# A signal for each page group's placed probabilities, and two waits instead of one before a chunk's value products

### What is the reference?

```python
def mla_sample_attend(q_lat, q_pe, ckv_past, kpe_past, ckv_new, kpe_new):
    s_past = (jnp.einsum('bqhc,bkc->bhqk', q_lat, ckv_past).astype(F32)
              + jnp.einsum('bqhr,bkr->bhqk', q_pe, kpe_past).astype(F32))
    ...
    p = jax.nn.softmax(jnp.concatenate([s_past, s_new], -1) * MLA_SCALE, -1).astype(ckv_past.dtype)
    return (jnp.einsum('bhqk,bkc->bqhc', p[..., :P], ckv_past)
            + jnp.einsum('bhqk,bkc->bqhc', p[..., P:], ckv_new))
```

### Which lines change?

ACT signals `pexpT_ready` after the fourth copy of a chunk as well as after the eighth, so the count rises by two a chunk. PE no longer waits once for all copies before the products: it waits ahead of the first product of each of the two groups, for that group's count. The wait of DVE at line 2107 names the same copies as before with the doubled count. The claim of the bank now stands ahead of the wait. Nothing else changes: the same instructions in the same order on every engine.

```diff
@@ PE, value products @@
                     v = c - 1
-                    pe.wait_ge(pexpT_ready, v + 1)
                     pv = claim(pe, ("pv", v), (groups_used, 2 * v + 2), pinned=6 + v % 2)
                     for i in range(2 * GP):
                         values, _ = page_slot(2 * v + i // GP)
                         t, g = i % GP, i % 4
+                        if t == 0:
+                            pe.wait_ge(pexpT_ready, 2 * v + i // GP + 1)
                         mm = pe.matmul(pv[g * QB:(g + 1) * QB, 0:KV], pexpT[:, v % 2, i * QB:(i + 1) * QB],
                                        values[:, t * KV:(t + 1) * KV], start=(i < 4), stop=(i >= 2 * GP - 4))
@@ DVE @@
                     if v >= 2:
-                        dve.wait_ge(pexpT_ready, v - 1)
+                        dve.wait_ge(pexpT_ready, 2 * (v - 1))
                     dve.transpose(pturn[0:TWO, v % 2, :], pexp[0:TWO, v % 2, 0:GC]).then_inc(probs_turned, 1)
@@ ACT @@
                         ins = act.activation(dst, src, ACT.Copy)
-                ins.then_inc(pexpT_ready, 1)
+                    ins.then_inc(pexpT_ready, 1)
                 if c % 2:
```

### What did one profiled run look like?

How to read it: one execution, slowest core, us unless ns; L and a number is a source line. 1 busy time by engine, 2 the same in 40 slices (tenths; PEclk the granted TensorE clock), 3 DMA queues, 4 the chain that set the end, 5 groups by cost and what they waited for, 6 DMA issues and landing times.

```text
span 2203.0 us, 35103 instructions
## 1 busy us (share of the span) xinstructions
PE 1995.9 (91%) x13348; PEld 1763.4 (80%) x13348; DVE 1141.7 (52%) x1857; ACT 780.4 (35%) x1440; POOL 536.6 (24%) x601
## 2 busy tenths in 40 slices
PE   7999988899999999999898688794999999999993
PEld 6888778877899999998644544584999999999992
DVE  4356374572333233242344388413766766776674
ACT  2344452331222122120134023204555555555552
POOL 0100101010033023200300134002644553463362
PEclk9999988887999999999898599897999999999996
DMA  8422200061233424042700457405967977886783
GB/s 209 129 58 58 60 1 4 1 185 31 66 87 82 120 67 130 14 122 66 278 20 20 153 209 298 154 1 177 301 201 216 302 219 214 250 267 194 231 232 129
DMA packets 323791, 305.96 MB, mean 139 GB/s; under 512 B 20557, under 2 KB 306656, under 8 KB 319552
## 3 DMA queue, kind: packets, MB, share of 16 engines
q1 hardware_dynamic: 305044, 225.73, 35.0%
q0 software_dynamic: 18640, 78.72, 10.4%
HBM read 276.42 MB, written 28.14 MB: 138 GB/s over the span
## 4 chain that ended last, share of the span: by engine, by line
PE 62%; issue 22%; DVE 7%; POOL 4%; ACT 3%; DMA 3%; SPq 0%; POOLq 0%; ACTq 0%; DVEq 0%
PE bank L1471 15%; PE bank L582 15%; PE bank L1467 7%; PE bank L1466 2%; POOL actL L2823 2%; PE bank L1375 1%; PE bank L875 1%; ACT memv L2650 1%; PE bank L887 1%; POOL actH L2820 1%; PE bank L1358 1%; PE bank L1077 1%; PE bank L1079 1%; PE bank L1081 1%; PE bank L1262 1%
## 5 line engine op out<-in xcount | busy, mean ns | idle before, releaser
L1471 PE MATMUL bank<-eh,ex_high 128*128 128x352 f32 x1232 | 353.2, 357 | 0.0
L582 PE MATMUL bank<-hT,w_ring 128*128 128x260 f32 x1440 | 327.7, 389 | 1.4 <-DVE hT L2130 0.8
L1467 PE MATMUL bank<-eh,gu_pair_low 128*128 128x176 f32 x1408 | 319.9, 248 | 0.0
L582 PEld LDWEIGHTS bank<-hT,w_ring 128*128 128x128 f32 x1440 | 277.1, 193 | 47.5 <-issue 3.4
L1467 PEld LDWEIGHTS bank<-eh,gu_pair_low 128*128 128x128 f32 x1408 | 265.4, 192 | 0.0
L2229 DVE TENSOR_TENSOR gu_pair_low<-gu_pair,ex_high 128x1024 fp32r<-128x1024 f32 x176 | 216.4, 1234 | 48.1 <-ACT ex_high L2701 48.1
L1471 PEld LDWEIGHTS bank<-eh,ex_high 128*128 128x128 f32 x1232 | 233.6, 190 | 0.0
L2701 ACT ACTIVATE ex_high<-gu_pair 128x1024 fp32r<-128x1024 f32 x176 | 179.4, 1049 | 33.1 <-DMA gu_pair<-in_we_up 27.7
L2295 ACT ACTIVATE arena<-bank 128x512 f32<-128x512 f32 (+4 forms) x176 | 76.7, 455 | 309.8 <-PE bank L582 124.6
L1471 PE MATMUL bank<-eact,ex_high 128*128 128x352 f32 x640 | 180.3, 355 | 0.0
L1467 PE MATMUL bank<-eact,down_pair_low 128*128 128x176 f32 x704 | 162.7, 246 | 0.0
(11 more groups left out here) (510 smaller groups left out, 3663.8 us busy)
## 6 DMA issues: line engine op xcount, KB each, us to landing
down_pair<-in_we_down SPq DMA_DIRECT2D x32, 1408.0 KB, 12.9
gu_pair<-in_we_gate SPq DMA_DIRECT2D x40, 1024.0 KB, 9.1
gu_pair<-in_we_up SPq DMA_DIRECT2D x40, 1024.0 KB, 7.9
w_ring<-in_w_in_a SPq DMA_DIRECT2D x26, 512.0 KB, 4.0
w_ring<-in_w_gate SPq DMA_DIRECT2D x22, 512.0 KB, 3.8
w_ring<-in_w_up SPq DMA_DIRECT2D x22, 512.0 KB, 3.9
arena<-in_w_down SPq DMA_DIRECT2D x16, 704.0 KB, 5.5
slots<-arena POOLq DMA_DIRECT2D x4, 2560.0 KB, 19.1
```

Of the source, the lines that this page charges most:

```text
L582: mm = pe.matmul(out[i][:, 0:hi - lo], w_ring[:, s, kt, :], rhs[:, kt, lo:hi], start=(kt == 0), stop=(kt == KT - 1))
L1467: mm = pe.matmul(out[:, 0:SLOTS], low, x[:, 0, :], start=False, stop=False)
L1471: mm = pe.matmul(out[:, 0:2 * SLOTS], top, x.rearrange("p a b -> p (a b)"), start=False, stop=last)
```

### How long did it take before?

| what | value |
|---|---|
| time, median of 3 runs | 2202.15 us |
| the three runs | 2198.89, 2202.15, 2206.69 us |
| span of the profiled execution | 2203.0 us |
| PE busy in it | 1995.9 us (91%) |
| DVE busy | 1141.7 us (52%) |
| ACT busy | 780.4 us (35%) |
| POOL busy | 536.6 us (24%) |
| mean granted clock of TensorE | 0.933 of full speed |

### Did it help?

New time over old: 0.9944, so faster.

The changed kernel takes 2192.88 us (median of 8 runs, 2184.38 to 2196.89), the kernel before 2203.22 on the same chips (8 runs, 2197.88 to 2213.11). The ratio is 0.9944 with an interval of 0.9922 to 0.9965, so the change is faster by 0.35 to 0.78%, some 8 to 17 us; the forecast was 2191.3. The profiled spans are 2203.0 and 2192.1, 10.9 apart. All lines from 1376 on are one higher than before (1375 is now 1376, 2078 is 2079); the order of the instructions on every engine is the same.

A forecast was written before the change was run, and what follows sets the result against it. No engine is full, so the stage is a loop of handovers between DVE, ACT and PE. Terms sum to 11.01 us, less 0.2: 10.8 off the median 2202.15 gives 2191.3 us, range 2185 to 2198.

The forecast's parts named there:

- first turn: First loop turn, from 1280.00: DVE stands 1.39 us at line 2078, so the whole 0.86 us is gained.
- six odd turns: Turns c = 3 to 13: products end 0.86 us earlier, 0.18 of DVE's idle at line 2073 stays; 0.86 each.
- six even turns: Turns c = 4 to 14: DVE gives only its gaps at 2078 and 2098, 0.44 us each; ends 0 and 0.86.
- turn of chunk 14: At 1404.47 PE had idled only 0.26 us before the products; they move up 0.26 to 0.44, taken as 0.44.
- last chunk: Copies from 1409.21: first half starts 1.05 us earlier, second follows without a gap, so the end moves by 1.05.
- second waits: PE's added wait before the second half costs where its signal is already set: 0.2 us in all, 1.6 at worst.
- All let through: Behind the stage (o projection, router, experts): all of the stage's gain reaches the end of the span, 10.8 us.
- clock rival: Stage end: clock stays at the upper level, 1.7 to 5.9 us more gained, 2185.4 to 2189.6; chance 0.1.
- Only the odd turns gaining: Even turns: DVE's two gaps do not close, sum loses 2.64 us, leaving 8.2 gained, 2194.0; chance 0.15.
- no effect: Products on PE: first half starts no earlier, held for another reason; 0 gain, 2202; chance 0.07, including later stages taking most back.
- Pages did not come late: Rival at line 2049: page loads land late, spare time falls from 0.63 to 0.38 us; slower, 2209; chance 0.03.
- The clock did not fall inside the loop: Rival in the loop: clock falls in each of 13 chunks, 1.71 us each, 22 less 11 gained, 2213; chance 0.01.

The follow-up runs named there:

- ten-copy pair: First copy of each half made twice, ten copies a chunk instead of eight: in the kernel before 2223.05 us, in the changed kernel 2189.12 us.
- one-wait pair: Changed kernel with PE waiting for both signals before the first product: wait behind the bank's claim 2204.93 us, ahead of it 2203.36 us.
- more DVE work: Two more small DVE instructions in the tail of a sample: in the kernel before 2205.56 us, in the changed kernel 2193.43 us.
- the bias on ACT and the shorter tail: Changed kernel with the exponential's bias made on ACT and the tail's reciprocal and scaling once behind the loop: 2188.57 us, ratio 0.9921.

### Why was the prediction right, step by step?

The forecast lay 1.6 us below the median and its mechanism held. That the two numbers lie so close is luck in part: the timed runs leave the gain anywhere between 8 and 17 us, and in the profiles errors cancel, as shown below. The stage by its terms, predicted and measured:

| term | predicted us | measured us |
|---|---|---|
| first turn | 0.86 | 0.84 |
| six odd turns | 5.16 | 5.09 |
| six even turns | 2.64 | 3.76 |
| turn of c = 15 | 0.86 | 0.85 |
| turn of chunk 14 | 0.44 | 0.46 |
| last chunk | 1.05 | 0.98 |
| second waits | -0.2 | in the rows above |
| stage | 10.8 | 11.98 |

- **Odd turns: right.** The 0.86 from half of the products, with 0.18 of idle left at line 2073, was measured as 0.85 and 0.19, and the ten-copy pair shows that it is the products and not the copies that set it.
- **Even turns: the mis-sized term.** I took DVE's two gaps, 0.24 + 0.20 = 0.44, as all that it could give. It gave 0.63. Two more rows of the kernel before show where from:

```profile
1301.10 0.24 DVE L2083 TENSOR_TENSOR convw<-small,convw 1x96 f32<-1x96 f32 x1
1301.38 1.25 DVE L2055 STREAM_TRANSPOSE arena<-w_ring 128x1024 f32<-128x1024 f32 x1
```

  By start to start, line 2078 came 0.93 after line 2049 (1299.93 to 1300.86) and now comes 0.63 after it: 0.30, not 0.24. Line 2049 takes 0.69 in both, so an instruction that waits for nothing starts 0.06 before the end of the one in front, and one that waits loses this too. From 2078 to 2083 it is 0.19 instead of 0.24 (0.05 more), from 2055 to 2098 1.24 instead of 1.44 (the 0.20 as forecast), and from the first of 2126 to 2068 0.28 instead of 0.35 (0.07, between the two instructions of that line, of which the first takes 0.17 instead of 0.24; why, stays open). Together 0.62, which is the 0.63 within the rounding of the rows. The end of 0.86 that the prediction gave for this term had room for it. The Trainium skill, page "Perfetto Trace Analysis", section "Optimizing Scalar/DVE Operations", says that the fixed data-access overhead of a DVE instruction (about 60 ns on SBUF) shows about doubled in the profile, because its write-acknowledgement half overlaps with the next instruction. The 0.06 is in line with that.
- **Last chunk: 0.98, not 1.05.** Its first half starts 0.11 to 0.14 after the fourth copy (1397.51 + 1.05 = 1398.56; 1398.67 and 1398.70), by the order of claim and wait that the one-wait pair shows. In all other chunks this 0.1 falls into the 0.18 by which the first half ends before the second can start. In the last chunk the second wait finds its signal set, and the products take 3.64 as before. All rows but the even turns lie 0.15 below the forecast together, so the second waits cost no more than about the 0.2 I took off, and the 1.6 of the worst case did not come.
- **All let through: not in this pair of profiles.** The first 128 matmuls of the projection took 29.81 before and 31.24 after, and the ten matmuls that count the tokens of each expert (line 1438, now 1439) 1.28 before and 2.28 after. The first two rows are of the kernel before, the third is of the changed one:

```profile
1424.40 29.81 PE L582 MATMUL bank<-hT,w_ring 128*128 128x260 f32 x128 [0.84 <-DVE hT L2130]
...
1500.57 1.28 PE L1438 MATMUL bank<-small,CF 128*128 128x32 f32 x10
```

```profile
1489.32 2.28 PE L1439 MATMUL bank<-small,CF 128*128 128x32 f32 x10
```

  The clock rose 3.1 us behind the start of the 128 before (1427.5) and 6.0 behind it now (1417.7); the 1.43 between is what the prediction priced at 1.5 as the opposite of its clock rival, named and left out of the sum. The other 1.0 is the clock too: it fell at 1489.4 now, as the ten matmuls began, and before only at 1502.6, behind them. Of the lead of 12.68 at the up-projection 11.25 are left behind the 128, 10.2 behind the ten, and 10.9 at the end of the span. The loss is no price of the early start: two kernels without it, that with one wait and that before with more DVE work, take 31.2 to 31.3 and 2.2 to 2.3 there, and two with it, those with ten copies and with more DVE work, 29.7 to 30.2 and 1.28. Why the clock rises and falls sooner or later there, no run shows.

  So the 10.8 met the profiled 10.9 by luck: the stage gave 1.2 more than the sum, nearly all of it in the even turns, 0.7 came from stages that the change leaves alone, and 1.7 were lost behind the stage.
- **Rivals.** The clock did not stay up: it fell at about 1397.2, before the last products, and they took 3.64 as before. Only the odd turns gaining is refuted by 8.33; no effect is refuted by the 16 weight loads ahead of the last copies. Pages did not come late: line 2050 shows no wait for a page in the loop, though the DMA share is 0.81 to 0.90. The clock did not fall inside the loop: the windows show 1.00 throughout, though PE now pauses between the halves too (0.29 us from the last start of one to the first of the other in the odd turn). The rule of the Trainium skill's page "TensorE: Matmul & The Clock Gate", section "A second HAM failure mode: psum-queue depth-cycling", that brief and frequent pauses of PE between groups of matmuls make its clock swing, would have let it fall here. The trace does not agree. The price of such a fall was sized right, though: 1.68 a turn in the kernel before with ten copies, against 1.71 in the prediction.

### What carries over to other kernels?

When a producer's short instructions feed a consumer that could start on a part of them, a signal for each part gains at most the part of the consumer's own time that fits into the shadow, here half of 1.75 us; read for each kind of turn which engine has no gap left, for that one takes over the bound. What a wait costs an engine is the distance from start to start with the wait and without it, not the idle time that is drawn. Before the gain is let through to the end, look where the clock is at the moment to which the work moves.

### What was not expected of the hardware?

- PE takes up its matmuls 0.1 us later when the wait for the data stands behind the bank's claim (turns 9.05) than ahead of it (8.96), one trace of each.
- With two more copies in a chunk the granted clock fell in seven of 13 turns at 1.68 us each, and in none with the same copies signalled in halves: the split kernel has PE idle for 1.10 and 0.20 us in a turn where the other has 2.36. It is one trace of each, and the idle time alone does not decide it.
- At the end of the stage the moment of the fall differs between kernels that differ little: the last products take 3.64 us in the changed kernel, 3.21 with two more instructions on DVE, 2.59 with the bias on ACT and the shorter tail. A difference of about 1 us there says nothing about an edit elsewhere. The same holds behind the stage, where the first 128 matmuls of the projection take from 29.7 to 31.3 us in the ten kernels, with the early start and without it.
